# A streaming-encoder block on eight cores: last weight slot in three transfers, first inputs merged, and purposeless matmuls before the first key product

## The chip, the cores and the metric

The kernel runs on all 8 cores of one Trainium2 chip, written directly in Bass (every engine's instruction stream and every semaphore wait is written by hand). The cores do not talk to each other; each computes one chunk of 64 frames, and the time is the device time of the slowest core in microseconds. The kernel before takes 236.24 us (median of three runs).

## The reference, cut to what matters

```python
for layer in range(DEPTH):                       # DEPTH = 1
    a = _rmsnorm(h, norm_mix_pre[layer])
    proj = a @ w_in[layer]                       # 1024 x 7680
    q_a, k_a, v_a, q_r, k_r, v_r, g_r, gate_a, gate_r = jnp.split(proj, SPLIT_OFFSETS, axis=-1)
    o_a = _window_attention_with_sinks(q_a, k_a, v_a, attn_sinks[layer])
    o_r = _retention(q_r, k_r, v_r, g_r)
    mixed = jax.nn.sigmoid(gate_a) * o_a + jax.nn.sigmoid(gate_r) * o_r
    h = h + _rmsnorm(mixed @ w_out[layer], norm_mix_post[layer])
    f = _rmsnorm(h, norm_ffn_pre[layer])
    f = jnp.square(jax.nn.relu(f @ w_up[layer])) @ w_down[layer]
    h = h + _rmsnorm(f, norm_ffn_post[layer])
return h[:, CHUNK:]
```

`h` is 48 rows of padding, 16 meta tokens and 512 frames of 1024 numbers. The retention needs the keys of all earlier frames, so each core computes the rotated keys of up to 528 positions itself.

## The kernel before

**The work.** A core has 64 own rows, 64 rows of the chunk before, 16 meta rows and up to 384 older rows (`CTX` = 528 columns once turned). All weights, float32, are streamed from HBM once: `STEPS` is the hand-written order of the weight tiles of 128 x 1024 numbers (512 KB), two of which make a *slot* of 1 MB, one transfer. The order is the retention keys `K` (four heads, two steps each, between other projections), the projections `qr`, `kv`, `qa`, `g`, `ga`, `v`, `gr`, then the output projection `wo`, then `up` (four groups of eight) and `dn` (32 steps).

**The queue.** SyncE (SP) issues all transfers into one queue, slot after slot, into a ring of 12 places that grows later (`raw_hi`, `raw_krot`, `raw_late`). `load(slot)` first waits until TensorE has finished the slot that held the place. Before slot `KEYS_FREE` the queue's program waits for the last rotated keys (`sp.wait_ge(k_parts, RH)`) and then loads `decay` (L376).

**The start.** Ahead of the weights come `post_src` (norm weights), `first` (identity matrix, turned meta tokens, two columns of norm weights: 136 KB), four tiles `rows[i]` of 128 input rows (512 KB each) and `w_first`, the two key tiles of the first slot (512 KB each). `first_keys` on TensorE: two matmuls that spread `post` over the partitions (L1088), eight transposes each of row tiles 0 and 1 (`turn_rows`, L1080), then the key products (`key_product`, L1073). VectorE multiplies each turned half tile by the norm column (`weigh`, L677), ScalarE rounds it to fp32r (`xw_hi_part`, L475) and also rounds the weights (`first_weights`, L480; L459). ScalarE's order is `xw_hi_part(0,0)`, `(0,1)`, `(1,0)`, `first_weights(0)`, `xw_hi_part(1,1)`, `first_weights(1)`. Keys are in three passes (hi x hi, hi x lo, lo x hi).

**The end.** `by_side` computes the last steps of `gr`, `wo` and `dn` in two column sides: for the last `BY_SIDE[kind]` steps side 0 (columns 0 to 255 of each half) is done for all of them, then side 1. ScalarE squares each side for the norm (`row_squares`, L596), TensorE sums over the halves (L1033), VectorE and GpSimd form the factor (L808, L446), VectorE adds the residual in two halves of 256 columns (L908) and SP stores each (L380). `side_products` holds the wait for a slot: `if side == 0 and s % 2 == 0: pe.wait_ge(*arrival(s))`.

A float32 matmul stands in the trace as two records, an fp32r matmul or a transpose as one.

Of the kernel before, what the change touches and what calls it, by code (L numbers as in the profile page):

```python
# [6 lines left out]
F32 = mybir.dt.float32  # L7
# [28 lines left out]
STEP = 1024  # L36

# [14 lines left out]
BY_SIDE = {"gr": 6, "wo": 4, "dn": 2}  # L52
# [37 lines left out]
def hybrid_block(nc, small, w_first, x_rows, meta_rows, post_in, weights, cos_sin_in, decay_in, mask_in, out):  # L90
    ctx = ExitStack()
    with ctx:
# [15 lines left out]
        first = keep("first", [P, P + KT * META + 2 * KT])  # L108
        ident = first[:, 0:P]
        xm32 = first[:, P:P + KT * META].rearrange("p (f c) -> p f c", f=KT)  # L110
        cols = first[:, P + KT * META:].rearrange("p (n f) -> p n f", n=2)
# [10 lines left out]
        neg_half = keep("neg_half", [P, 2])  # L122
# [88 lines left out]
        first_landed, hi_ready, lo_ready, step_done = sem("first_landed"), sem("hi_ready"), sem("lo_ready"), sem("step_done")  # L211
        raw_landed = [sem(f"raw_landed{i}") for i in range(N_PLACES)]
        rows_landed = [sem(f"rows_landed{i}") for i in range(4)]
        small_landed, turned, first_hi = sem("small_landed"), sem("turned"), sem("first_hi")
# [53 lines left out]
        def arrival(s):  # L268

            place = SLOT_PLACE[s // 2]  # L270
            return (first_landed, 16) if s == 0 else (raw_landed[place], 16 * SLOT_PLACE[:s // 2 + 1].count(place))
# [12 lines left out]
        def xw32(i):  # L284
            return x_flat[:, D * i:D * (i + 1)].rearrange("p (f c) -> p f c", f=KT)

# [52 lines left out]
        @block.sync  # L339
        def _(sp):  # L340
            def load(slot):
                if SLOT_TENANT[slot] is not None:
                    sp.wait_ge(step_done, 2 * SLOT_TENANT[slot] + 2)
                if slot == KEYS_FREE:
                    sp.wait_ge(step_done, AT["K", 3, 1] + 1)
                if slot == SCORES_FREE:
                    sp.wait_ge(s_done, 4)
                if slot == MIXER_FREE:
                    sp.wait_ge(mx_ready, 4)
                sp.dma_start(raw_slot(slot).rearrange("p a c -> p (a c)"), weights[slot]).then_inc(raw_landed[SLOT_PLACE[slot]], 16)  # L350

            def load_rows(i):
                sp.dma_start(rows[:, i, :], x_rows[i]).then_inc(rows_landed[i], 16)
# [18 lines left out]
            for slot in range(RAW, N_SLOTS):  # L372
# [12 lines left out]
        def _(pool):  # L385
# [11 lines left out]
            def make_constants():  # L397
                pool.wait_ge(small_landed, 16)
# [44 lines left out]
            nc.gpsimd.tensor_tensor(head_rs, head_rs, neg_half[:], ALU.pow).then_inc(head_pow, 1)  # L443
# [6 lines left out]
        def _(act):  # L450
# [49 lines left out]
            def first_squares():  # L500
                act.wait_ge(xw_lo_ready, 4)
                squares(0, rows[:, 0, :], P, 0)
                squares(1, m_in[:], META, 4)
# [7 lines left out]
            def own_rows():  # L511
                for half in range(2):
                    last = nc.scalar.activation(x_own[half * Q:half * Q + Q, :], rows[OWN, 0, half * COLS:(half + 1) * COLS], ACT.Copy)
                last.then_inc(x_own_ready, 1)
# [18 lines left out]
            def rows_hi(i):  # L533
                if i == 0:
                    act.wait_ge(step_done, AT["K", 3, 1] + 1)
                nc.scalar.activation(r_hi[:, i, :], rows[:, i, :], ACT.Copy).then_inc(r_hi_ready, 1)
# [75 lines left out]
            act.wait_ge(small_landed, 16)  # L612
# [51 lines left out]
        def _(dve):  # L664
# [78 lines left out]
            def rows_lo(i):  # L743
                dve.wait_ge(r_hi_ready, i + 1)
                nc.vector.tensor_tensor(rows_low[:, i, :], rows[:, i, :], f32(r_hi[:, i, :]), ALU.subtract).then_inc(r_lo_ready, 1)
# [90 lines left out]
            dve.wait_ge(small_landed, 16)  # L836
# [75 lines left out]
        def _(pe):  # L912
# [164 lines left out]
            def turn_rows(i):  # L1077
                pe.wait_ge(rows_landed[i], 16)
                for f in range(KT):
                    last = nc.tensor.transpose(turned_ps(i)[:, f, :], rows[:, i, f * P:(f + 1) * P], ident)  # L1080
                    if f % 4 == 3:
                        last.then_inc(turned, 1)

            def first_keys():
# [90 lines left out]
            def side_products(s, step, side):  # L1175
# [155 lines left out]
def build():  # L1331
    nc = bass.Bass("TRN2", target_bir_lowering=False)
    shapes = {"small": (P, P + KT * META + 2 * KT), "w_first": (2, P, STEP), "x_rows": (4, P, D), "meta_rows": (META, D), "post_in": (2, P + 2 * COLS),
# [40 lines left out]
```

## Time and profile before

| what | value |
|---|---|
| time, three runs | 235.94, 236.24, 237.16 us |
| the profiled execution: its own time | 235.98 us |
| its span (slowest core, core 2) | 234.5 us |
| spans of cores 0 to 7 | 233.3, 234.3, 234.5, 229.1, 234.0, 232.2, 233.7, 231.3 us |
| TensorE busy, core 2 | 211.7 us, 90% of the span |
| bytes moved, core 2 | 73.19 MB, mean 312 GB/s |

The profiled execution's own time is 1.5 us above the longest span: what lies around the first and the last recorded instruction. It is 0.26 us under the median. Times inside the trace are counted from each core's own first instruction. A dash between shapes such as `128*64 128x256` is partitions x columns of the weights, then partitions x columns of the result. PEclk of 1.00 is the full clock of 2.4 GHz and 0.50 is 1.2 GHz; before the first record of the clock the column prints 1.00 whatever the clock was.

### The profile page before, as it was taken

What the parts mean: (1) busy time and instruction counts of PE and PEld (TensorE: products, weight loads), DVE (VectorE), ACT (ScalarE), POOL (GpSimd) and SP (SyncE); (2) the same over time, 40 slices, a digit from 0 to 9 for tenths busy, and PEclk for the clock granted to TensorE, in tenths of its full rate; (3) what the DMA queues carried; (4) which work ended last, traced back from release to release, by engine and by line L of the source; (5) the groups of instructions that cost most, each with busy time, mean ns of one, the idle gap of its engine ahead of it and who ended that gap; (6) DMA issues with size and microseconds to landing.
All of it is one profiled execution on the core that took longest, in us unless ns stands there. A gap on an engine that the chain in (4) does not pass through costs nothing.

```text
span 234.5 us, 3868 instructions; the slowest of 8 cores (229.1 to 234.5 us)
## 1 busy us (share of the span) xinstructions
PE 211.7 (90%) x1482; PEld 138.2 (59%) x1482; DVE 73.1 (31%) x117; ACT 56.8 (24%) x114; POOL 28.0 (12%) x43
## 2 busy tenths in 40 slices
PE   5469999999999999999999999999999999856671
PEld 1359959969864399353878775643333266544340
DVE  0196363073293020987402023124221121000003
ACT  2373172121147421695003221211110110000000
POOL 1010046060360500700000001000000000000000
PEclk9997999999999999999999999999999999999997
DMA  4999999999999996599999999999999999999931
GB/s 92 296 332 331 334 356 338 335 340 338 348 342 358 302 328 217 174 298 303 345 338 352 342 344 351 335 345 351 352 323 365 335 321 299 356 333 351 376 162 45
DMA packets 11142, 73.19 MB, mean 312 GB/s; under 512 B 1250, under 2 KB 1762, under 8 KB 2804
## 3 DMA queue, kind: packets, MB, share of 16 engines
q1 hardware_dynamic: 11124, 72.94, 92.0%
q8 instruction: 12, 0.20, 0.4%
q14 instruction: 6, 0.05, 0.1%
HBM read 72.68 MB, written 0.26 MB: 311 GB/s over the span
## 4 chain that ended last, share of the span: by engine, by line
PE 72%; DMA 17%; SPq 5%; DVE 2%; ACT 2%; issue 1%; POOLq 0%; DVEq 0%; ACTq 0%
PE ps L1172 22%; PE ps L1073 20%; DMA raw_late<-in_weights 14%; PE ps L1191 7%; SPq L350 4%; DMA rows<-in_x_rows 3%; PE ps L1161 3%; PE ps L1080 2%; PE ps L990 2%; PE ps L991 2%; PE ps L992 2%; PE ps L969 2%; PE ps L1152 1%; PE ps L1155 1%; PE ps L923 1%
## 5 line engine op out<-in xcount | busy, mean ns | idle before, releaser
L1191 PE MATMUL ps<-raw,ut 128*64 128x256 f32 x192 | 22.8, 382 | 8.0 <-DMA raw<-in_weights 8.0
L1172 PE MATMUL ps<-raw,xo 128*64 128x512 f32 x128 | 30.1, 601 | 0.0
L1191 PEld LDWEIGHTS ps<-raw,ut 128*64 128x64 f32 x192 | 14.7, 137 | 16.2 <-issue 12.0
L671 DVE TENSOR_TENSOR w_lo<-raw,w_hi 128x1024 fp32r<-128x1024 f32 x12 | 17.3, 1453 | 13.5 <-ACT w_hi L459 13.5
L1073 PE MATMUL ps<-xw_hi,w_hi 128*128 128x264 f32 x128 | 18.9, 300 | 1.9 <-ACT w_hi L480 1.7
L1073 PEld LDWEIGHTS ps<-xw_hi,w_hi 128*128 128x128 f32 x128 | 17.0, 197 | 5.0 <-issue 5.0
L1073 PE MATMUL ps<-xw_lo,w_hi 128*128 128x264 f32 x128 | 17.0, 285 | 0.0
L1073 PE MATMUL ps<-xw_hi,w_lo 128*128 128x264 f32 x128 | 16.9, 285 | 0.0
L459 ACT ACTIVATE w_hi<-raw 128x1024 fp32r<-128x1024 f32 x11 | 11.5, 1056 | 20.5 <-PE ps L1073 16.1
L1172 PE MATMUL ps<-raw,fx 128*64 128x512 f32 x72 | 16.4, 596 | 0.0
L1172 PEld LDWEIGHTS ps<-raw,xo 128*64 128x64 f32 x128 | 8.2, 136 | 13.7 <-issue 12.7
L1073 PEld LDWEIGHTS ps<-xw_hi,w_lo 128*128 128x128 f32 x128 | 16.2, 188 | 0.0
L1073 PEld LDWEIGHTS ps<-xw_lo,w_hi 128*128 128x128 f32 x128 | 16.1, 188 | 0.0
L708 DVE TENSOR_TENSOR krot<-ps,cos_sin 128x528 f32<-128x528 f32 x8 | 5.6, 702 | 24.3 <-PE ps L1073 24.3
L446 POOL TENSOR_TENSOR stat<-stat,neg_half 128x1 f32<-128x1 f32 x3 | 1.6, 541 | 88.3 <-DVE stat L808 88.3
L900 DVE TENSOR_TENSOR y<-ps,post 128x256 f32<-128x256 f32 x1 | 0.4, 425 | 34.6 <-ACT u_nat L596 34.6
L413 POOL TENSOR_TENSOR krot<-krot,k_part 128x528 f32<-128x528 f32 x4 | 5.3, 1318 | 47.7 <-DVE k_part L710 47.7
L1172 PEld LDWEIGHTS ps<-raw,fx 128*64 128x64 f32 x72 | 4.9, 136 | 8.9 <-issue 8.7
L596 ACT ACTIVATE u_nat<-ps 128x256 f32<-128x256 f32 x2 | 0.8, 385 | 38.4 <-PE ps L1191 38.4
L990 PE MATMUL ps<-p_hi,r_hi 128*128 128x256 f32 x32 | 9.4, 293 | 0.0
L415 POOL TENSOR_TENSOR krot<-krot,k_part 128x528 f32<-128x528 f32 x4 | 9.2, 2304 | 0.0
L1172 PE MATMUL ps<-raw_late,fx 128*64 128x512 f32 x40 | 9.2, 597 | 0.0
(188 smaller groups left out, 289.5 us busy)
## 6 DMA issues: line engine op xcount, KB each, us to landing
raw<-in_weights SPq DMA_DIRECT2D x52, 1024.0 KB, 20.4
raw_late<-in_weights SPq DMA_DIRECT2D x6, 1024.0 KB, 21.8
raw_krot<-in_weights SPq DMA_DIRECT2D x4, 1024.0 KB, 25.0
raw_hi<-in_weights SPq DMA_DIRECT2D x3, 1024.0 KB, 12.4
rows<-in_x_rows SPq DMA_DIRECT2D x4, 512.0 KB, 9.7
raw<-in_w_first SPq DMA_DIRECT2D x2, 512.0 KB, 10.2
cos_sin<-in_cos_sin SPq DMA_DIRECT2D x1, 528.0 KB, 12.5
decay<-in_decay SPq DMA_DIRECT2D x1, 528.0 KB, 7.5
```

What stands on the lines that cost most here:

```text
L350: sp.dma_start(raw_slot(slot).rearrange("p a c -> p (a c)"), weights[slot]).then_inc(raw_landed[SLOT_PLACE[slot]], 16)
L413: nc.gpsimd.tensor_tensor(krot[:, 2 * hd, :], krot[:, 2 * hd, :], k_part[:, 0], ALU.subtract)
L415: nc.gpsimd.tensor_tensor(krot[:, 2 * hd + 1, :], krot[:, 2 * hd + 1, :], k_part[:, 1], ALU.add).then_inc(krot_ready, 1)
L459: nc.scalar.activation(hi_of(s), raw_of(s), ACT.Copy).then_inc(hi_ready, 1)
L671: nc.vector.tensor_tensor(lo_of(s), raw_of(s), f32(hi_of(s)), ALU.subtract).then_inc(lo_ready, 1)
L708: nc.vector.tensor_tensor(krot[:, 2 * hd + e].rearrange("p (a c) -> p a c", a=2), key_ps[0], cos_sin[:, e].rearrange("p (a c) -> p a c", a ...
L969: last = mm(ps[u * Q:u * Q + Q, 4 + n, 0:HALF], qrot[:, f, :], krot[:, f, c * HALF:(c + 1) * HALF], start=e == 0, stop=e == 1)
L990: mm(pa_ps(f), r_hi[:, t, x], p_hi[:, t, :], start=t == 0 and f % 2 == 0, stop=False, skip_group_check=True)
L1073: last = mm(key_ps[part][:, n, :], wk[:, k * P:(k + 1) * P], x[:, k, n * HALF:(n + 1) * HALF], start=n_pass == 0 and k == 0, stop=n_pass = ...
L1161: last = mm(dst, pa[:, part, 2 * s_half + u, :], w[:, s_half * COLS + u * 256:s_half * COLS + u * 256 + 256], start=part == 0 and u == 0, ...
L1172: last = mm(bank(g)[half * Q:half * Q + Q], x[:, part, :], w[:, half * COLS:(half + 1) * COLS], start=s == FIRST[g], stop=s == LAST[g])
L1191: last = mm(dst[half * Q:half * Q + Q], x[:, part, :], w[:, at:at + 2 * P], start=s == FIRST[kind, idx], stop=s == LAST[kind, idx])
```

## The change

Five edits. (1) `first` and row tile 0 arrive in one transfer `head` of 128 x 1296 numbers; the constants are read from there. (2) The first key tile arrives in two transfers of 256 KB, each with a semaphore, and `first_weights(a)` waits for its half. (3) On TensorE three float32 matmuls of 128 columns on `post_src` are issued between the post spread and the transposes, and six of 128 x 128 by 128 on the identity between the transposes and the first key product; their results are never read. (4) The last slot arrives in three transfers, 512 KB and two of 256 KB (one for each column side of the last step, in rows of 1 KB), and only the last step is computed by side. (5) The last residual addition and the store are one instruction and one transfer each.

```diff
-BY_SIDE = {"gr": 6, "wo": 4, "dn": 2}
+BY_SIDE = {"gr": 6, "wo": 4, "dn": 1}
...
+        with ExitStack() as arriving:
+            head = arriving.enter_context(nc.sbuf_tensor("head", [P, HEAD + D], F32))
+        first = keep("first", [P, HEAD])
+        ident = head[:, 0:P]
...
-            sp.dma_start(first[:], small).then_inc(small_landed, 16)
-            load_rows(0)
+            sp.dma_start(head[:], head_in).then_inc(rows_landed[0], 16)
             load_rows(1)
-            sp.dma_start(raw[:, 0, 0, :], w_first[0]).then_inc(first_landed, 16)
+            for a in range(2):
+                sp.dma_start(raw[:, 0, 0, 512 * a:512 * a + 512], w_first[0][:, 512 * a:512 * a + 512]).then_inc(first_landed[a], 16)
             sp.dma_start(raw[:, 0, 1, :], w_first[1]).then_inc(raw_landed[0], 16)
...
-            for c in range(2):
-                sp.wait_ge(o_ready, c + 1)
-                sp.dma_start(out[:, 256 * c:256 * c + 256], y[:, 256 * c:256 * c + 256]).then_inc(stored, 16)
-            sp.wait_ge(stored, 16 * 2)
+            slot = N_SLOTS - 1
+            sp.wait_ge(step_done, 2 * SLOT_TENANT[slot] + 2)
+            sp.dma_start(raw_slot(slot)[:, 0, :], weights[slot][:, 0:STEP]).then_inc(raw_landed[SLOT_PLACE[slot]], 16)
+            for side in range(2):
+                sp.dma_start(raw_slot(slot)[:, 1, :].rearrange("p (h c) -> p h c", h=2)[:, :, SIDES[side]],
+                             weights[slot][:, STEP:].rearrange("p (h c) -> p h c", h=2)[:, :, SIDES[side]]).then_inc(last_landed[side], 16)
+            sp.wait_ge(o_ready, 1)
+            sp.dma_start(out, y[:]).then_inc(stored, 16)
+            sp.wait_ge(stored, 16)
...
             def first_weights(a):
-                act.wait_ge(*arrival(0))
+                act.wait_ge(first_landed[a], 16)
...
-            for c in range(2):
-                half = slice(256 * c, 256 * c + 256)
-                nc.vector.scalar_tensor_tensor(out=y[:, half], in0=y[:, half], scalar=row_rs[:, 2:3], in1=h[:, half], op0=ALU.mult, op1=ALU.add).then_inc(o_ready, 1)
+            nc.vector.scalar_tensor_tensor(out=y[:], in0=y[:], scalar=row_rs[:, 2:3], in1=h[:], op0=ALU.mult, op1=ALU.add).then_inc(o_ready, 1)
...
-                pe.wait_ge(small_landed, 16)
+                for _ in range(3):
+                    mm(ps[:, 1, 0:P], post_src[:, 0:P], post_src[:, P:2 * P], start=True, stop=True)
                 for i in range(2):
                     turn_rows(i)
+                for _ in range(6):
+                    mm(ps[:, 1, 0:P], ident, ident, start=True, stop=True)
...
+                if s == N_STEPS - 1:
+                    pe.wait_ge(last_landed[side], 16)
```

TensorE's stream at its start, the kernel before (`first` holds the identity, each row is an instruction and its count):

```order
L1088 MATMUL ps<-post_src 128x512 x2
L1080 MATMUL ps<-first,rows 128x128 x16
L1073 MATMUL ps<-xw_hi,w_hi 128x264 x16
L1080 MATMUL ps<-first,rows 128x128 x16
L1073 MATMUL ps<-xw_lo,w_hi 128x264 x16
```

The same place of TensorE's stream now, with row tile 0 in `head`:

```order
L1099 MATMUL ps<-post_src 128x512 x2
L1102 MATMUL ps<-post_src 128x128 x3
L1091 MATMUL ps<-head 128x128 x8
L1091 MATMUL ps<-head,rows 128x128 x8
L1106 MATMUL ps<-head 128x128 x6
L1084 MATMUL ps<-xw_hi,w_hi 128x264 x16
L1091 MATMUL ps<-head,rows 128x128 x16
L1084 MATMUL ps<-xw_lo,w_hi 128x264 x16
```

Three and six matmuls have come in, before and behind the transposes of tiles 0 and 1; nothing else there has moved.

TensorE's end with its waits, before (`raw_landed15` is the last slot's place):

```order
L1191 MATMUL ps<-raw,ut 64x256 [waits raw_landed4]
L1191 MATMUL ps<-raw,ut 64x256 x7
L1191 MATMUL ps<-raw_late,ut 64x256 [waits raw_landed15]
L1191 MATMUL ps<-raw_late,ut 64x256 x7
L1033 MATMUL ps<-stat,const 128x1 [waits y_sq,both_ready]
```

And now:

```order
L1207 MATMUL ps<-raw,ut 64x256 [waits raw_landed4]
L1207 MATMUL ps<-raw,ut 64x256 x7
L1207 MATMUL ps<-raw_late,ut 64x256 [waits raw_landed15]
L1207 MATMUL ps<-raw_late,ut 64x256 x3
L1207 MATMUL ps<-raw_late,ut 64x256 [waits last_landed0]
L1207 MATMUL ps<-raw_late,ut 64x256
L1207 MATMUL ps<-raw_late,ut 64x256 [waits last_landed1]
L1207 MATMUL ps<-raw_late,ut 64x256
L1044 MATMUL ps<-stat,const 128x1 [waits y_sq,both_ready]
```

The eight matmuls of the last slot are the same eight, now behind three waits: four, two and two.

## Rows read from the trace of the kernel before

**Rows 1.** The page: 40 slices of the span, core 2.

```profile
PEclk9997999999999999999999999999999999999997
DMA  4999999999999996599999999999999999999931
```

**Rows 2.** The chain that ended last, core 2: start us, us, what.

```profile
1.90 7.62 DMA rows<-in_x_rows
...
194.53 32.26 DMA raw_late<-in_weights
...
226.92 1.96 PE ps L1191 x16
228.96 0.38 ACT u_nat L596
```

**Rows 3.** Windows of core 2: busy us by engine, PEclk, DMA share, GB/s.

```profile
90.00:95.00 5.00, 5.00 (x38) 4.00 (x39) 1.11 (x2) 1.25 (x2) 0.00 (x0) 1.00 0.29 116
95.00:100.00 5.00, 5.00 (x52) 2.06 (x50) 5.00 (x9) 2.73 (x4) 4.64 (x4) 1.00 0.69 217
```

**Rows 4.** The same windows of core 3.

```profile
90.00:95.00 5.00, 5.00 (x50) 2.08 (x52) 4.81 (x6) 3.90 (x4) 3.34 (x2) 1.00 0.84 311
95.00:100.00 5.00, 5.00 (x34) 2.28 (x32) 4.58 (x9) 3.50 (x9) 1.37 (x3) 1.00 0.97 359
```

**Rows 5.** The issue of `decay` on cores 2, 4 and 3.

```profile
L376 SPq DMA_DIRECT2D decay<-in_decay x1: 328/328/328, 96.6 to 96.6; - x1
...
L376 SPq DMA_DIRECT2D decay<-in_decay x1: 328/328/328, 94.4 to 94.4; - x1
...
L376 SPq DMA_DIRECT2D decay<-in_decay x1: 328/328/328, 92.9 to 92.9; - x1
```

**Rows 6.** TensorE's start on core 2: start us, us, instruction, count, idle before.

```profile
2.79 3.75 PE L1088 MATMUL ps<-post_src 2*128 2x512 f32 x4 [2.79 <-DMA post_src<-in_post_in]
9.65 3.65 PE L1080 MATMUL ps<-first,rows 128*128 128x128 f32 x16 [3.11 <-DMA rows<-in_x_rows]
14.74 0.72 PE L1073 MATMUL ps<-xw_hi,w_hi 128*128 128x264 f32 x4 [1.44 <-ACT w_hi L480]
15.68 0.72 PE L1073 MATMUL ps<-xw_hi,w_hi 128*128 128x264 f32 x4 [0.22 <-ACT w_hi L480]
```

**Rows 7.** TensorE's start on core 3.

```profile
6.54 3.65 PE L1080 MATMUL ps<-first,rows 128*128 128x128 f32 x16
11.63 3.98 PE L1073 MATMUL ps<-xw_hi,w_hi 128*128 128x264 f32 x16 [1.44 <-ACT w_hi L480]
15.41 2.04 PE L1080 MATMUL ps<-first,rows 128*128 128x128 f32 x16
17.21 2.07 PE L1073 MATMUL ps<-xw_lo,w_hi 128*128 128x264 f32 x15
```

**Rows 8.** Windows of core 2 around the first key products.

```profile
13.20:16.60 3.40, 1.54 (x9) 1.09 (x9) 3.24 (x6) 3.14 (x5) 0.51 (x2) 1.00 1.02 345
16.60:20.00 3.40, 3.37 (x15) 3.40 (x16) 1.62 (x3) 0.00 (x0) 0.00 (x0) 0.50 1.01 338
20.00:24.00 4.00, 4.00 (x36) 4.00 (x35) 3.99 (x6) 2.35 (x4) 0.00 (x0) 1.00 0.99 334
```

**Rows 9.** TensorE on core 1, whose first product waits longest.

```profile
7.55 3.79 PE L1080 MATMUL ps<-first,rows 128*128 128x128 f32 x16 [1.02 <-DMA rows<-in_x_rows]
13.60 3.98 PE L1073 MATMUL ps<-xw_hi,w_hi 128*128 128x264 f32 x16 [2.27 <-ACT w_hi L480]
```

**Rows 10.** The end of core 2 in order of time.

```profile
224.63 1.95 PE L1191 MATMUL ps<-raw,ut 128*64 128x256 f32 x16 [1.04 <-DMA raw<-in_weights]
...
231.40 0.88 DVE L908 SCALAR_TENSOR_TENSOR y<-y,stat,h 128x256 f32<-128x256 f32 x2 [0.48 <-POOL stat L446]
231.95 0.82 SPq L380 DMA_DIRECT2D out<-y  x2
```

**Rows 11.** The page's list of transfers: KB each, median us to landing.

```profile
out<-y SPq DMA_DIRECT2D x2, 128.0 KB, 1.7
```

More of the change, by code:

```diff
@@ L36 @@
 STEP = 1024
+HEAD = P + KT * META + 2 * KT
 STEPS = []
@@ L87, with hybrid_block @@
 STAT_COL = {"recent": 0, "old": 1, "meta": 4}
-def hybrid_block(nc, small, w_first, x_rows, meta_rows, post_in, weights, cos_sin_in, decay_in, mask_in, out):
+def hybrid_block(nc, head_in, w_first, x_rows, meta_rows, post_in, weights, cos_sin_in, decay_in, mask_in, out):
     ctx = ExitStack()
@@ L107, in hybrid_block @@
         both, fold_m = const[:, 0:P], const[0:M_PACK, P:P + META]
[L108 to L111, printed above, removed]
         warm = keep("warm", [P, 4])
@@ L121, in hybrid_block @@
         row_ms, row_rs = stat[:, 32:37], stat[:, 37:40]
-        neg_half = keep("neg_half", [P, 2])
+        neg_half = keep("neg_half", [P, 8])
+        with ExitStack() as arriving:
+            head = arriving.enter_context(nc.sbuf_tensor("head", [P, HEAD + D], F32))
+        first = keep("first", [P, HEAD])
+        ident = head[:, 0:P]
+        xm32 = head[:, P:P + KT * META].rearrange("p (f c) -> p f c", f=KT)
+        cols = head[:, P + KT * META:HEAD].rearrange("p (n f) -> p n f", n=2)
         mixer = ExitStack()
@@ L209, in hybrid_block @@
         ps = ctx.enter_context(nc.psum_tensor("ps", [P, 8, COLS], F32))
-        first_landed, hi_ready, lo_ready, step_done = sem("first_landed"), sem("hi_ready"), sem("lo_ready"), sem("step_done")
+        first_landed = [sem(f"first_landed{a}") for a in range(2)]
+        hi_ready, lo_ready, step_done = sem("hi_ready"), sem("lo_ready"), sem("step_done")
         raw_landed = [sem(f"raw_landed{i}") for i in range(N_PLACES)]
         rows_landed = [sem(f"rows_landed{i}") for i in range(4)]
-        small_landed, turned, first_hi = sem("small_landed"), sem("turned"), sem("first_hi")
+        last_landed = [sem(f"last_landed{side}") for side in range(2)]
+        turned, first_hi = sem("turned"), sem("first_hi")
         meta_landed, trig_landed, late_landed, post_landed = (sem(n) for n in ("meta_landed", "trig_landed", "late_landed", "post_landed"))
@@ L270, in arrival @@
             place = SLOT_PLACE[s // 2]
-            return (first_landed, 16) if s == 0 else (raw_landed[place], 16 * SLOT_PLACE[:s // 2 + 1].count(place))
+            return (raw_landed[place], 16 * SLOT_PLACE[:s // 2 + 1].count(place))
         def split_count(s):
@@ L285, in xw32, with row_tile @@
             return x_flat[:, D * i:D * (i + 1)].rearrange("p (f c) -> p f c", f=KT)
+        def row_tile(i):
+            return rows[:, i, :] if i else head[:, HEAD:]
         def turned_ps(i):
@@ L371, in _ @@
             sp.dma_start(late_in[:], mask_in).then_inc(late_landed, 16)
-            for slot in range(RAW, N_SLOTS):
+            for slot in range(RAW, N_SLOTS - 1):
                 if slot == KEYS_FREE:
@@ L501, in first_squares @@
                 act.wait_ge(xw_lo_ready, 4)
-                squares(0, rows[:, 0, :], P, 0)
+                squares(0, head[:, HEAD:], P, 0)
                 squares(1, m_in[:], META, 4)
@@ L512, in own_rows @@
                 for half in range(2):
-                    last = nc.scalar.activation(x_own[half * Q:half * Q + Q, :], rows[OWN, 0, half * COLS:(half + 1) * COLS], ACT.Copy)
+                    last = nc.scalar.activation(x_own[half * Q:half * Q + Q, :], head[OWN, HEAD + half * COLS:HEAD + (half + 1) * COLS], ACT.Copy)
                 last.then_inc(x_own_ready, 1)
@@ L535, in rows_hi @@
                     act.wait_ge(step_done, AT["K", 3, 1] + 1)
-                nc.scalar.activation(r_hi[:, i, :], rows[:, i, :], ACT.Copy).then_inc(r_hi_ready, 1)
+                nc.scalar.activation(r_hi[:, i, :], row_tile(i), ACT.Copy).then_inc(r_hi_ready, 1)
             def rows_pack():
@@ L744, in rows_lo @@
                 dve.wait_ge(r_hi_ready, i + 1)
-                nc.vector.tensor_tensor(rows_low[:, i, :], rows[:, i, :], f32(r_hi[:, i, :]), ALU.subtract).then_inc(r_lo_ready, 1)
+                nc.vector.tensor_tensor(rows_low[:, i, :], row_tile(i), f32(r_hi[:, i, :]), ALU.subtract).then_inc(r_lo_ready, 1)
             def rows_pack_lo():
@@ L1079, in turn_rows @@
                 for f in range(KT):
-                    last = nc.tensor.transpose(turned_ps(i)[:, f, :], rows[:, i, f * P:(f + 1) * P], ident)
+                    last = nc.tensor.transpose(turned_ps(i)[:, f, :], row_tile(i)[:, f * P:(f + 1) * P], ident)
                     if f % 4 == 3:
@@ L1332, in build @@
     nc = bass.Bass("TRN2", target_bir_lowering=False)
-    shapes = {"small": (P, P + KT * META + 2 * KT), "w_first": (2, P, STEP), "x_rows": (4, P, D), "meta_rows": (META, D), "post_in": (2, P + 2 * COLS),
+    shapes = {"head": (P, HEAD + D), "w_first": (2, P, STEP), "x_rows": (3, P, D), "meta_rows": (META, D), "post_in": (2, P + 2 * COLS),
               "weights": (N_SLOTS, P, 2 * STEP), "cos_sin": (P, 2, CTX),
@@ L1368 @@
         rows[2 * Q + OLD - n_old:] = frames[0:n_old]
-        given = {**shared, "x_rows": rows.reshape(4, P, D), **tables(core, sinks)}
+        given = {**shared, "head": np.ascontiguousarray(np.concatenate([small, rows[0:P]], axis=1)), "x_rows": np.ascontiguousarray(rows[P:].reshape(3, P, D)), **tables(core, sinks)}
         maps.append({f"in_{n}": a for n, a in given.items()})
```

12 lines of the change are left out of this document (6 added, 6 removed).

## The prediction

> **What bounds the kernel now.** I read four views in this order.
>
> First the page's slices [rows 1]: the transfer engines are full from the second slice to the end, except for a dip about 90 us in. TensorE's clock has one dip, in the third slice. So there are two phases with a joint between them.
>
> Second, the chain that ended last [rows 2]. It begins with the row tiles of the start and then runs through TensorE; its second half is one transfer, the last slot's, issued at 194.53 us and landed at 226.79 us. Behind it stands one slot's work on TensorE (226.92 to 228.88), then the norm and the store.
>
> Third, the windows at the dip. On core 2 the transfer engines are used 0.29 and 0.69 of the time from 90 to 95 and 95 to 100 us [rows 3]: 3.55 + 1.55 = 5.1 us idle. On core 3 it is 0.84 and 0.97, so 0.95 us idle [rows 4]. What ends the idleness is `decay` and the slots behind it, issued once the last keys are rotated: 96.6 us on core 2, 94.4 us on core 4, 92.9 us on core 3 [rows 5]. After this the queue never runs dry. The rest of the stream is therefore a block of fixed length, and a core that reaches this point x earlier should end nearly x earlier, as long as there is idleness left to take away.
>
> Fourth, the start, as everything before the joint is a chain on TensorE. Core 2 begins its transposes at 9.65 and its first key product at 14.74 us [rows 6]; core 3 at 6.54 and 11.63 [rows 7]. The distance is 5.09 us on both. From the first product to `decay` it is 96.6 - 14.74 = 81.9 us on core 2 and 92.9 - 11.63 = 81.3 us on core 3. So a core's first product time fixes its joint to some tenths.
>
> **The clock at the start.** On core 2 the granted clock fell to 0.50 from 16.60 to 20.00 us, after a stretch (13.20 to 16.60) in which TensorE was busy 1.54 of 3.40 us, mostly idle between transposes and first product [rows 8]. On core 3 sixteen first products took 3.98 us, 0.25 us each, and the fifteen from 17.21 took 2.07, 0.14 each [rows 7]: these too began at the lower level. So in both cases about 4 us of products run at 1.2 GHz and would take about 2 us at 2.4 GHz. The Trainium skill, page "TensorE: Matmul & The Clock Gate", section "What's actually happening", says that an idle array falls to 1.2 GHz and a busy one is raised to 2.4 GHz, and that for modelling the ramp is less than 1% of a typical kernel; the trace's 2 us of 234.5 agree with both.
>
> **The start, part by part.** One transposed tile costs 3.65 / 16 = 0.23 us per record of 128 columns at the start, and the post spread 3.75 / 4 = 0.94 us per record of 512 columns, again 0.23 us per 128 [rows 6]. The three matmuls on `post_src` are six records: 1.4 us. TensorE is free of the post spread at 6.54 us, so the transposes can't begin before 7.9 us. That is 1.4 us later on core 3, 0.4 us later on core 1 (7.55 now [rows 9]), and no loss on core 2, whose tile lands late. `head` is issued one issue earlier than tile 0 was, 0.82 / 2 = 0.41 us [rows 10], and has the same bytes ahead of it, so core 2 begins at about 9.2 us if the same thing holds it up.
>
> The six matmuls on the identity are twelve records: 12 x 0.23 = 2.7 us at the lower clock, 1.4 us at the full one. They fill the hole between the transposes and the first product, 5.09 - 3.65 = 1.44 us wide [rows 6, 7]. At the full clock they fit it; at the lower clock they push the first product back by 1.3 us. Which it is depends on when the clock is raised, and that differs by core: core 2's was raised before its products began [rows 8], core 3's about when its second transposes ran [rows 7]. With TensorE busy without a break from 2.8 us, I take the rise halfway, inside the fillers: first product at 7.9 + 5.09 + 0.5 = 13.5 us, between 13.0 and 14.3.
>
> The other half of the first weights no longer holds the first product. On core 1 the first product waits 2.27 us, ended by the rounding of the weights [rows 9], instead of the 1.44 us of core 3: 0.83 us of it is the landing. A half tile of 256 KB and one issue less bring that to nothing. Before, the products then go through in steps of 0.94 us for four (14.74, 15.68) as ScalarE delivers them [rows 6], so of the 2 us that the full clock offers, some 0.9 us are lost to that pace: 1.1 us gained. From first product to `decay` I count 81.3 - 1.1 + 0.2 = 80.4 us, the 0.2 for products that still start low.
>
> Joint: 13.5 + 80.4 = 93.9 us (93.2 to 94.9). Core 2 gains 2.7 us, core 4 (94.4) 0.5 us, core 3 (92.9) loses 1.0 us. VectorE and ScalarE behind this have a hole too: VectorE is busy 1.62 of the 3.40 us to 20.00 and 3.99 of the next 4.00 [rows 8], so more than about 2 us could not be taken up.
>
> **What reaches the slowest core.** The span is the longest of eight. Core 2 (234.5) would fall to 231.8 and core 1 (234.3) by 1.2 (its first product comes from 13.60 to about 13.5 us and its products gain from the full clock: 0.1 + 1.1), but core 4 stands at 234.0 with only 0.5 to gain. The longest becomes about 233.5: 0.9 us off 234.5. Ends between 0 (a late `head` or a late rise of the clock on one of the long cores) and 2.0 (all joints near 93.2).
>
> **The end, part by part.** Before, the last slot's sixteen records take 1.96 us after landing [rows 2]. Split in three, only four of them wait for the last byte. But TensorE is not waiting long there: the slot before starts at 224.63 and is busy until 226.58 [rows 10], so it stands idle only 0.34 us before 226.92. Records follow each other pipelined at 0.11 us (1.95 less the length of one, over fifteen), so an unbroken row saves 226.92 - 224.63 - 16 x 0.11 = 0.5 us. That, and not the 1.5 us that twelve records less would suggest, is the gain on core 2. Against it: ScalarE squares side 0 and side 1 one after the other, 0.38 us and a read of the sum for each [rows 2], and side 0 now ends only 0.45 us before side 1: 0.1 us lost. The two residual halves of 0.88 us become one of about 0.7, and the second store's issue need not wait for the first [rows 10]: 0.2 us gained. Sum for the end: 0.6 us, ends 0.2 and 1.2.
>
> A rule speaks against this edit. In this case's rows two stores of 128 KB, issued 0.41 us apart, both land about 1.7 us after their issue [rows 10, 11]: small transfers overlap and don't queue up their latencies. The Trainium skill, page "DMA: Bandwidth & Descriptors", section "Rules for kernel authors", wants many small transfers merged into one large one, of 1 MiB for the best bandwidth; by it the last slot would land later. The rows of the stores speak for at most a few tenths, and TensorE's backlog covers them.
>
> **Sum.** Against the profiled execution: 235.98 - 0.9 - 0.6 = 234.5 us. The median of the runs is 0.26 us above it; I put the measured time at 234.6 us. What a measurement can tell from no change is about 0.5%, 1.2 us.
>
> **Rivals.**
> (a) The start brings the slowest core nothing: transposes held up by 0.4 to 1.4 us and fillers at the lower clock take what the clock gives. For: cores 4 and 3 lose as much as they gain. Against: cores 1 and 2, the longest, gain in every reading. Time: 235.98 - 0.6 = 235.4, with a small gain 235.1.
> (b) The fillers hold the first product back: on a core whose `head` lands as late as core 2's tile, transposes begin at 9.65, end at 13.3, and twelve records at the lower clock last until 16.0 us, 1.3 us after today's 14.74. This decides if the clock is not raised before 13.3 us on such a core, and then the products begin low as well. Time: 235.98 + 1.3 - 0.6 = 236.7; above 237.4, the bound for slower, only if `head` lands 0.7 us later still.
> (c) The last slot lands later in three pieces. If the pieces' latencies added (1.7 us each against one, rows 11), the last would land up to 3.4 us later: 235.98 - 0.9 + 3.4 - 0.5 = 238. Against it stand the two stores that overlap.
> (d) The joint moves 1:1 but the cores share memory, and the idle time that core 2 gives up was speed for the others. Then the stream lengthens and the gain at the joint is halved: 235.98 - 0.45 - 0.6 = 234.9, inside my own range.
>
> **How the numbers follow.** Forecast with (d), 233.2 to 235.05 us: 0.58. (a): 0.26. (b): 0.11, of which 0.04 is slower by over 0.5%. (c): 0.05, of which 0.03 is slower. Faster by over 0.5% (below 235.05): 0.58; within 0.5%: 0.35; slower (above 237.4): 0.07. The range is 233.0 to 236.6: it leaves out gains over 3 us and the worse half of (b) and (c).
>
> **What would show it.** Right: first L1084 product between 13.0 and 14.3 us on all cores, sixteen of them in less than 3.6 us; PEclk without 0.50 behind it; `decay` issued at 93.2 to 94.9 us with the spread between the cores under 2 us; less idleness from 90 to 100 us; the last slot's records directly behind the slot before; store issued once. Wrong: a first product after 14.7 us, a `decay` issue at 94.4 or later on most cores with the spans unchanged, or a last landing that doesn't follow the joint.

## The result, and the profile after

| what | before | changed |
|---|---|---|
| ratio of the times, with its 95% interval | 1 | 0.9939 [0.9915, 0.9963] |
| median of the undisturbed executions, their number | 235.62 us (13) | 234.33 us (6) |
| executions left out of it, some 11 us longer | 1 of 14 | 8 of 14 |
| the profiled execution: its own time | 235.98 us | 233.67 us |
| its longest span | 234.5 us (core 2) | 232.1 us (core 0) |
| spans of cores 0 to 7 | 233.3, 234.3, 234.5, 229.1, 234.0, 232.2, 233.7, 231.3 us | 232.1, 230.0, 231.2, 231.1, 231.5, 230.7, 231.7, 231.7 us |
| issue of `decay`, mean of the cores, and ends | 94.4 us (92.9 to 96.6) | 93.2 us (93.1 to 93.3) |

The change gains 0.6%, 1.3 us between the two medians. The executions left out had cores 0 and 1 at a granted clock of about 0.87, as had 74 of 102 executions of all the kernels here with matmuls on the identity and 28 of 122 of those without, for a cause that no run shows; where a kernel's profile is one of them, only its cores 2 to 7 are read.

The slices of the page (core 0), which answer to [rows 1]: the clock's dip in the third slice is gone, and so is the dip of the transfers at 90 us.

```profile
PEclk9999999999999999999999999999999999999998
DMA  5999999999999999999999999999999999999931
```

TensorE's start on core 0: start us, busy us, instruction, count, and in brackets the idle time before it with what ended it. It answers to [rows 6, 7].

```profile
2.76 3.75 PE L1099 MATMUL ps<-post_src 2*128 2x512 f32 x4 [2.76 <-DMA post_src<-in_post_in]
6.30 1.48 PE L1102 MATMUL ps<-post_src 2*128 2x128 f32 x6
7.71 1.97 PE L1091 MATMUL ps<-head 128*128 128x128 f32 x8
9.47 1.91 PE L1091 MATMUL ps<-head,rows 128*128 128x128 f32 x8
11.18 1.87 PE L1106 MATMUL ps<-head 128*128 128x128 f32 x12
12.83 0.72 PE L1084 MATMUL ps<-xw_hi,w_hi 128*128 128x264 f32 x4
13.77 0.72 PE L1084 MATMUL ps<-xw_hi,w_hi 128*128 128x264 f32 x4 [0.22 <-ACT w_hi L493]
14.72 1.22 PE L1084 MATMUL ps<-xw_hi,w_hi 128*128 128x264 f32 x8 [0.23 <-ACT w_hi L472]
15.77 1.91 PE L1091 MATMUL ps<-head,rows 128*128 128x128 f32 x16
```

And the same of core 5, where the six matmuls take longest:

```profile
11.21 2.75 PE L1106 MATMUL ps<-head 128*128 128x128 f32 x12
13.63 2.32 PE L1084 MATMUL ps<-xw_hi,w_hi 128*128 128x264 f32 x16
15.79 1.91 PE L1091 MATMUL ps<-head,rows 128*128 128x128 f32 x16
```

The reader is to see three things. No core waits for its first tile any more: the eight start their transposes between 7.71 and 7.88 us (6.46 to 9.65 before). TensorE is never idle from 2.8 us to the first product, and the twelve records of the six matmuls, 0.23 us each at first, speed up inside their group on every core but core 5: they take 1.65 to 2.75 us over the cores, where all at the lower clock would be 2.7. And sixteen first products now take 2.3 us on core 5, and on core 0 3.1 us with two waits of 0.2 us for ScalarE, instead of 3.98 [rows 7]. On both cores the second transposes begin at the same time, 15.77 and 15.79 us, though the first products began 0.8 us apart.

The issue of `decay`, on cores 2, 0 and 1, answers to [rows 5]:

```profile
L384 SPq DMA_DIRECT2D decay<-in_decay x1: 328/328/328, 93.1 to 93.1; - x1
L384 SPq DMA_DIRECT2D decay<-in_decay x1: 328/328/328, 93.2 to 93.2; - x1
L384 SPq DMA_DIRECT2D decay<-in_decay x1: 328/328/328, 93.3 to 93.3; - x1
```

Windows of core 2 at the dip (busy us and counts of TensorE, its loads, VectorE, ScalarE and GpSimd, then PEclk, DMA share, GB/s), which answer to [rows 3]:

```profile
90.00:95.00 5.00, 5.00 (x52) 2.20 (x52) 4.60 (x6) 3.90 (x4) 3.14 (x2) 1.00 0.77 275
95.00:100.00 5.00, 5.00 (x32) 2.16 (x31) 4.58 (x9) 3.30 (x8) 1.59 (x3) 1.00 0.98 299
```

The idle transfer time here falls from 5.1 us to (1 - 0.77 + 1 - 0.98) x 5 = 1.25 us.

The end of core 0 in order of time answers to [rows 2, 10]:

```profile
222.68 1.95 PE L1207 MATMUL ps<-raw,ut 128*64 128x256 f32 x16 [1.60 <-DMA raw<-in_weights]
...
224.43 1.93 PE L1207 MATMUL ps<-raw_late,ut 128*64 128x256 f32 x16
226.07 0.39 ACT L609 ACTIVATE u_nat<-ps 128x256 f32<-128x256 f32 x1 [39.49 <-PE ps L1207]
...
226.45 0.39 ACT L609 ACTIVATE u_nat<-ps 128x256 f32<-128x256 f32 x1
...
227.18 0.58 PE L1044 MATMUL ps<-stat,const 128*128 128x1 f32 x4 [0.82 <-ACT u_nat L609]
...
228.87 0.75 DVE L919 SCALAR_TENSOR_TENSOR y<-y,stat,h 128x512 f32<-128x512 f32 x1 [0.48 <-POOL stat L459]
229.70 0.36 SPq L393 DMA_DIRECT2D out<-y  x1
```

The last slot's sixteen records follow the slot before in one row, 1.75 us behind its start, where [rows 10, 2] had 2.29 us between the two (224.63 and 226.92). On cores 1 and 2 the last slot is still waited for, by 0.3 and 0.2 us; here core 1:

```profile
222.36 2.00 PE L1207 MATMUL ps<-raw_late,ut 128*64 128x256 f32 x16 [0.31 <-DMA raw_late<-in_weights]
```

The last part is slower. The single store of 256 KB lands 2.2 us after its issue on core 0 (2.0 to 2.2 over the cores, mean 2.1), each of the two before in 1.7 to 1.8 [rows 11]:

```profile
DMA to landing us min/median/max: 2.2/2.2/2.2
```

### The profile page after: what moved, and what is told of

It is laid out like the page before. It is cut to its first block, busy times and chain, and to the rows that moved or that the text cites. A ratio compares the mean times of both kernels' runs of the same rounds, so it can differ in the third digit from the quotient of the medians.

```text
span 232.1 us, 3904 instructions; the slowest of 8 cores (230.0 to 232.1 us)
## 1 busy us (share of the span) xinstructions
PE 212.4 (91%) x1500; PEld 140.0 (60%) x1500; DVE 73.0 (31%) x116; ACT 56.7 (24%) x114; POOL 28.0 (12%) x43
## 4 chain that ended last, share of the span: by engine, by line
PE 74%; DMA 15%; SPq 4%; DVE 2%; ACT 2%; issue 1%; POOLq 0%; ACTq 0%; DVEq 0%
PE ps L1186 22%; PE ps L1084 20%; DMA raw<-in_weights 14%; PE ps L1207 8%; SPq L358 4%; PE ps L1175 3%; PE ps L1001 2%; PE ps L1091 2%; PE ps L1002 2%; PE ps L1003 2%; PE ps L1099 2%; PE ps L980 2%; PE ps L1166 1%; PE ps L1169 1%; PE ps L934 1%
## 5 line engine op out<-in xcount | busy, mean ns | idle before, releaser
L1084 PE MATMUL ps<-xw_hi,w_hi 128*128 128x264 f32 x128 | 18.0, 290 | 0.4 <-ACT w_hi L472 0.2
L1084 PEld LDWEIGHTS ps<-xw_hi,w_hi 128*128 128x128 f32 x128 | 16.2, 188 | 3.2 <-issue 3.2
L1084 PE MATMUL ps<-xw_hi,w_lo 128*128 128x264 f32 x128 | 16.9, 285 | 0.0
```

The costliest lines, as they stand in the source:

```text
L1084: last = mm(key_ps[part][:, n, :], wk[:, k * P:(k + 1) * P], x[:, k, n * HALF:(n + 1) * HALF], start=n_pass == 0 and k == 0, stop=n_pass = ...
```

## The experiments

Four distances are read in each of the kernels below, as means over the cores: T, the first transpose; from T to the issue of `decay` (the start's compute); from `decay` to the sum's matmul behind the last slot (the stream); from that matmul to the end of the span (norm and store). Before they are 7.40, 87.0, 133.6 and 4.77 us; changed 7.76, 85.4, 133.1 and 4.92 us. Their changes add up to the mean span's: +0.36 - 1.60 - 0.46 + 0.15 = -1.55 us, 232.80 to 231.25.

### The purposeless matmuls out, in, and one group at a time

```diff
-                for _ in range(3):
-                    mm(ps[:, 1, 0:P], post_src[:, 0:P], post_src[:, P:2 * P], start=True, stop=True)
...
-                for _ in range(6):
-                    mm(ps[:, 1, 0:P], ident, ident, start=True, stop=True)
```

**The changed kernel without both groups.** 

> The changed kernel without the three and the six purposeless matmuls; transfers and end as changed. Theory of the prediction (the joint, the issue of decay, sets the time and the fillers move it by way of the clock): the first key product comes at 11.5 to 14 us, spread over the cores as head and the first weights land; sixteen first products take about 4 us again (0.25 us each); decay is issued at 93 to 96 us with a spread of 2 us or more between the cores; time against the changed kernel 0.5 to 1.5 us longer. Rival (the merged and split transfers made the start even, the fillers do nothing): decay within 0.3 us of 93.2 us on all cores, time as the changed kernel within 0.4 us.

Measured: 0.9958 [0.9935, 0.9981] of before. First products begin at 11.56 to 13.08 us, earlier than with the fillers, and the sixteen take 3.5 to 4.1 us; T to `decay` is 87.0 us as before the change, `decay` is issued at 92.8 to 94.9 us (mean 93.9). The ratio is 0.2%, 0.4 us, above the changed kernel's, inside both intervals; the mean span is 0.6 us longer (231.86 against 231.25). TensorE on core 2:

```profile
7.05 1.94 PE L1091 MATMUL ps<-head 128*128 128x128 f32 x8 [0.53 <-DMA head<-in_head]
9.20 1.94 PE L1091 MATMUL ps<-head,rows 128*128 128x128 f32 x8 [0.21 <-DMA rows<-in_x_rows]
12.58 4.09 PE L1084 MATMUL ps<-xw_hi,w_hi 128*128 128x264 f32 x16 [1.44 <-ACT w_hi L493]
16.47 1.94 PE L1091 MATMUL ps<-head,rows 128*128 128x128 f32 x16
```

The hole of 1.44 us before the first product is back, and the products are back at 0.26 us each. They begin 0.45 us earlier than in the changed kernel's core 2 and end 0.8 us later (16.67 against 14.70 + 1.21 = 15.91 us).

**The kernel before with both groups added and nothing else.** 

> The kernel before with the three and the six purposeless matmuls alone. Theory: most of the gain at the joint comes from them: first product at 12.9 to 14.3 us where the row tile lands by 7.9 us, later where it lands late; sixteen first products in under 3 us where the clock is up; decay at 93.2 to 95.5 us, time 0.5 to 1.2 us under the kernel before. Rival (the transfers did it): no gain, or a loss on cores whose row tile lands late, decay at 95 to 97 us there.

Measured: 0.9973 [0.9947, 0.9999], from four executions; first products at 12.85 to 13.47 us, T to `decay` 85.5 us, `decay` at 93.1 to 93.8 us (mean 93.3, against 94.4). Nearly the whole gain at the joint is there with the fillers alone, 1.1 of 1.2 us. It is worth 0.27% or 0.6 us to the time, though the interval's upper end, 0.9999, only just excludes no gain; the mean span falls by 0.85 us, from 232.80 to 231.95.

**Only the three on `post_src`** (the group of six out). 

> The changed kernel with the three matmuls on the post source, without the six on the identity. Theory (it is the filled hole between the transposes and the first product that brings the clock): transposes from 7.7 us, first product at 12.8 to 13.0 us, granted clock 0.50 again behind it on most cores, decay at 94.2 to 95.3 us, the latest of all; time 0.5 to 1.5 us over the changed kernel. Rival (the longer activity ahead is what counts): decay at 93.2 us.

Measured: 0.9978 [0.9951, 1.0005], 0.4% above the changed kernel's, with intervals that overlap; T to `decay` 86.9 us, `decay` at 93.8 to 95.5 us. TensorE on core 2, and its windows (columns as above):

```profile
9.51 1.83 PE L1091 MATMUL ps<-head,rows 128*128 128x128 f32 x8
12.87 0.72 PE L1084 MATMUL ps<-xw_hi,w_hi 128*128 128x264 f32 x4 [1.52 <-ACT w_hi L493]
13.80 0.73 PE L1084 MATMUL ps<-xw_hi,w_hi 128*128 128x264 f32 x4 [0.21 <-ACT w_hi L493]
14.75 2.10 PE L1084 MATMUL ps<-xw_hi,w_hi 128*128 128x264 f32 x8 [0.22 <-ACT w_hi L472]
16.65 2.56 PE L1091 MATMUL ps<-head,rows 128*128 128x128 f32 x16
```

```profile
13.00:16.50 3.50, 3.06 (x16) 2.69 (x17) 2.95 (x5) 1.61 (x3) 0.00 (x0) 0.72 1.03 333
16.50:20.00 3.50, 3.50 (x26) 3.50 (x26) 2.19 (x3) 1.26 (x2) 0.00 (x0) 0.79 1.01 324
```

The clock had risen before the hole: the second eight transposes take 1.83 us (1.91 to 1.94 in the rows above, at the lower level), and the first four products run at 0.18 us each. Then, behind a stretch that held an idle 1.5 us, it falls: the granted clock is 0.72 and 0.79 in the two windows, and the last eight products take 2.10 us where the changed kernel's took 1.21. So it is the six matmuls in the hole that keep the clock; the three ahead of the transposes alone don't do it. The Trainium skill, page "TensorE: Matmul & The Clock Gate", section "What's actually happening", has an idle array lowered to 1.2 GHz and a busy one raised to 2.4; these rows agree, and the 0.6 us that the fillers are worth are 0.3% of the kernel, inside the less than 1% that it gives for the ramp.

**Only the six on the identity** (the group of three out). 

> The changed kernel without the three matmuls on the post source; the six on the identity stay. Theory: transposes start at 6.3 to 7.4 us again where head has landed, the first product comes 0 to 1 us earlier, but the clock rises later or falls again on some cores (the array has a hole before the transposes), so decay is issued at 92.6 to 94.5 us with more spread; time within 0.5 us of the changed kernel. Rival (the three only cost time): first product 11.6 to 12.8 us with the clock up, decay 91.9 to 92.6 us, 0.5 us faster at most, since only 0.2 to 1.5 us of idle transfer time are left.

Measured: 0.9918 [0.9889, 0.9947]; T at 6.44 to 7.31 us, first products at 11.55 to 13.46, T to `decay` 85.8 us, `decay` at 92.0 to 93.4 us (mean 92.7; four cores at 92.0 to 92.3). Core 1:

```profile
6.57 1.97 PE L1091 MATMUL ps<-head 128*128 128x128 f32 x8
8.33 1.92 PE L1091 MATMUL ps<-head,rows 128*128 128x128 f32 x8
10.04 2.19 PE L1104 MATMUL ps<-head 128*128 128x128 f32 x12
11.98 1.37 PE L1084 MATMUL ps<-xw_hi,w_hi 128*128 128x264 f32 x8
```

The transposes are those of core 0 above, 1.15 us earlier. The three matmuls hold up the transposes on every core whose `head` has landed, by 0.9 us in the mean. They buy back 0.4 us of this, as the mean distance from T to `decay` is 85.4 us with them and 85.8 without; it is 86.0 to 86.3 us on the four cores whose transposes waited for `head` (from 7.07 us on) and 85.4 to 85.7 on the four whose did not, so only where there is a hole do they give anything back. The mean joint gains 0.5 us by leaving them out. In the ratio that is 0.2%, inside the intervals of both.

**Twenty instead of six on the identity.** 

> The changed kernel with twenty instead of six matmuls on the identity: fourteen more, twenty-eight records of about 0.115 us at the full clock, so the first product comes 3.0 to 3.4 us later (at 16.0 to 16.8 us). Theory (all cores' joint moves the end one to one): decay at 96.2 to 96.7 us on all cores, time 2.6 to 3.3 us over the changed kernel. Rival (shared memory gives the time back, the stream's own rate sets the end): time less than 1.5 us over the changed kernel.

```diff
-                for _ in range(6):
+                for _ in range(20):
                     mm(ps[:, 1, 0:P], ident, ident, start=True, stop=True)
```

Measured: 1.0072 [1.0032, 1.0113], from three executions; on core 0 the forty records keep TensorE until 16.9 us:

```profile
11.39 5.75 PE L1106 MATMUL ps<-head 128*128 128x128 f32 x40
16.90 2.20 PE L1084 MATMUL ps<-xw_hi,w_hi 128*128 128x264 f32 x16
```

`decay` goes out at 94.8 to 96.3 us (96.2 to 96.7 expected), mean 95.6: 2.4 us later than changed. From the first product to it are 79.4 us on every core, for no product waits for ScalarE now. The mean span is 233.4 against 231.25, 2.1 us longer; the profiled execution 236.32 against 233.67, 2.65 us; the ratio is 1.3%, 3.1 us, above that of the changed kernel. In the mean over the cores a later joint comes out at the end nearly one for one, with `decay` to the sum at 132.9 against 133.1 us. Half of it, as rival (d) has it, would be 1.2 us. Rival (d) speaks of an earlier joint; there the fillers alone brought 0.85 us of mean span for 1.1 us at the joint.

### The end alone, and its parts

**The kernel before with the new end** (edits 4 and 5). 

> The kernel before with the new end alone (last slot in three transfers, last step by side, one residual addition, one store). Theory: 0.6 us faster than the kernel before (0.2 to 1.2), start and joint as before (first product 11.6 to 14.7 us, decay 92.9 to 96.6 us). Rival: 1.5 us faster.

Its edit is the change's diff from `BY_SIDE` and from the last slot's transfers on, without `head`, the half tiles and the fillers. Measured: 0.9979 [0.9962, 0.9996]; `decay` to the sum 132.8 us against 133.6, and the sum to the end 4.83 against 4.77. Its start is that of the kernel before, and still its mean joint is 94.0 us where that had 94.4: without the fillers 0.4 us lie between two executions.

**The changed kernel with the old end.** 

> The changed kernel with the end of the kernel before: last slot in one transfer, its two steps by side, residual and store in two halves. Theory: TensorE's backlog hides most of the split, so the end costs only 0.6 us more than in the changed kernel (from last product row to end of span); the start is untouched (decay at 93.1 to 93.3 us). Rival (the last slot's records wait for the last byte, the split saves their time): 1.3 to 1.7 us more. Against the kernel before: 0.8 to 1.2 us faster by the theory.

The reverse edit. No ratio came of it. Cores 2 to 7: `decay` at 93.1 to 93.9 us, so the joint does not hang on the end; `decay` to the sum 133.8 us (changed, same cores: 133.2), the sum to the end 4.80 (4.94).

**The changed kernel with the last slot in one transfer, but the single store.** 

> The changed kernel with the last slot again in one transfer and its two steps by side; the one residual addition and the one store are kept. Theory: TensorE's backlog hides most of the split, so its records run on for 0.3 to 0.6 us longer from the same joint; 0.2 to 0.6 us slower than the changed kernel. Rival: 1.0 to 1.5 us slower.

```diff
-BY_SIDE = {"gr": 6, "wo": 4, "dn": 1}
+BY_SIDE = {"gr": 6, "wo": 4, "dn": 2}
...
-            for slot in range(RAW, N_SLOTS - 1):
+            for slot in range(RAW, N_SLOTS):
...
-            slot = N_SLOTS - 1
-            sp.wait_ge(step_done, 2 * SLOT_TENANT[slot] + 2)
-            sp.dma_start(raw_slot(slot)[:, 0, :], weights[slot][:, 0:STEP]).then_inc(raw_landed[SLOT_PLACE[slot]], 16)
-            for side in range(2):
...
-                if s == N_STEPS - 1:
-                    pe.wait_ge(last_landed[side], 16)
```

Measured: 0.9966 [0.9928, 1.0004], from two executions, and 133.2 us from `decay` to the sum on cores 2 to 7, the same as the changed kernel's. In the time this run tells nothing apart: its interval holds both the changed kernel's 0.9939 and a loss of the whole end. Its rows do show what the split does. The last two slots on core 2:

```profile
221.29 1.95 PE L1199 MATMUL ps<-raw,ut 128*64 128x256 f32 x16 [0.94 <-DMA raw<-in_weights]
223.76 1.95 PE L1199 MATMUL ps<-raw_late,ut 128*64 128x256 f32 x16 [0.52 <-DMA raw_late<-in_weights]
```

From the start of the slot before the last to the sum's matmul it is 5.2 to 6.1 us on these cores, mean 5.5, against 4.5 to 5.1, mean 4.7, in the changed kernel and 5.1 to 5.8, mean 5.3, before. That the whole from `decay` is equal all the same is since the slot before the last began 0.9 us sooner in this profile, 127.7 us behind `decay` against 128.6; whether the split delays that slot or this is spread between executions is open.

**The slot before the last in two transfers as well.** 

> The changed kernel with the slot before the last also in two transfers of 512 KB, one for each step. Theory (what is left at the end is TensorE's backlog from the moment the slot before the last lands): its first step starts about 1 us earlier, the last records end 0.3 to 0.7 us earlier, bounded by the last byte; 0.3 to 0.6 us faster than the changed kernel. Rival (the landing of the last byte, not the backlog, holds the end; more pieces land later): no gain or up to 0.5 us slower.

```diff
-            for slot in range(RAW, N_SLOTS - 1):
+            for slot in range(RAW, N_SLOTS - 2):
...
+            slot = N_SLOTS - 2
+            sp.wait_ge(step_done, 2 * SLOT_TENANT[slot] + 2)
+            for a in range(2):
+                sp.dma_start(raw_slot(slot)[:, a, :], weights[slot][:, a * STEP:(a + 1) * STEP]).then_inc(prev_landed if a else raw_landed[SLOT_PLACE[slot]], 16)
...
+                if side == 0 and s == N_STEPS - 3:
+                    pe.wait_ge(prev_landed, 16)
```

Measured: no ratio (two executions count, 233.72 and 234.54 us); cores 2 to 7 have 133.0 us from `decay` to the sum (132.0 to 134.0) against 133.2, and a mean span of 231.2 against 231.3. No gain that these rows could show, and none excluded.

**The changed kernel once more.** 

> The changed kernel itself once more, on the chip on which the next three run. Both theories: 0.989 to 0.997 of the kernel before; decay at 93.1 to 93.4 us.

Measured: no ratio; cores 2 to 7 repeat the distances: `decay` at 93.1 to 93.3 us, 133.1 us to the sum, 4.89 to the end. So the means of six cores repeated within 0.1 us, and the evenness of the joint is no chance of one execution.

**The changed kernel with two residual halves and two stores** (edit 5 undone). 

> The changed kernel with the residual addition and the store in two halves of 256 columns again. Theory from the traces (the one store of 256 KB takes 2.4 us from issue to the end, the second of two 128 KB stores 2.05 us): from the sum's matmul to the end of the span 4.75 us instead of 4.9 us, so 0.1 to 0.2 us less. Rival (the prediction's: one store saves 0.2 us): 5.1 us, 0.2 us more.

```diff
-            sp.wait_ge(o_ready, 1)
-            sp.dma_start(out, y[:]).then_inc(stored, 16)
+            for c in range(2):
+                sp.wait_ge(o_ready, c + 1)
+                sp.dma_start(out[:, 256 * c:256 * c + 256], y[:, 256 * c:256 * c + 256]).then_inc(stored, 16)
...
-            nc.vector.scalar_tensor_tensor(out=y[:], in0=y[:], scalar=row_rs[:, 2:3], in1=h[:], op0=ALU.mult, op1=ALU.add).then_inc(o_ready, 1)
+            for c in range(2):
+                half = slice(256 * c, 256 * c + 256)
+                nc.vector.scalar_tensor_tensor(out=y[:, half], in0=y[:, half], scalar=row_rs[:, 2:3], in1=h[:, half], op0=ALU.mult, op1=ALU.add).then_inc(o_ready, 1)
```

Measured: 0.9929 [0.9900, 0.9957], from three executions; in the time it is not to be told from the changed kernel's 0.9939. Core 0, span 231.8 us:

```profile
227.04 0.58 PE L1047 MATMUL ps<-stat,const 128*128 128x1 f32 x4 [0.83 <-ACT u_nat L610]
...
228.74 0.88 DVE L922 SCALAR_TENSOR_TENSOR y<-y,stat,h 128x256 f32<-128x256 f32 x2 [0.48 <-POOL stat L460]
229.29 0.83 SPq L394 DMA_DIRECT2D out<-y  x2
```

```profile
DMA to landing us min/median/max: 1.7/1.7/1.7
```

From the sum to the end it is 4.76 us (4.71 to 4.80 over the cores), against 4.92 (4.77 to 5.08). Over all kernels the two stores give 4.75 to 4.80 us and the single one 4.82 to 4.94. The first of the two is issued at 229.29, 2.25 us behind the sum's matmul (the single one 2.52), the second at 229.7. The single store is issued 0.15 us earlier than the second of the two and takes about 0.35 us longer to land (a mean of 2.1 against 1.7 to 1.8 over the cores). By these two figures 0.2 us would be lost; 0.16 is what the spans show. The Trainium skill, page "DMA: Bandwidth & Descriptors", section "Rules for kernel authors", wants many small transfers coalesced into one large one; for these two of 128 KB at the end of a kernel the measurement decides against it, by 0.1 to 0.15 us of the trace.

**Six on the identity alone, and two stores.** 

> The changed kernel without the three matmuls on the post source and with two stores: the version to which the experiments point. Decay at 92.0 to 93.5 us; 0.2 to 0.8 us under the changed kernel, held back by the transfers, which have under 1 us of idleness left at the joint. Rival (nothing left to win at the joint): within 0.2 us of the changed kernel.

Measured: 0.9890 [0.9846, 0.9935], from two executions (233.92 and 233.07 us), the lowest ratio here; on cores 2 to 7 `decay` at 91.9 to 93.5 us, the sum to the end 4.76 us, spans of 228.7 to 231.1 us. By the point values it beats the changed kernel by 0.5%, 1.2 us, more than was expected, but the intervals overlap; that it is faster than the kernel before is shown.

## Why the prediction held, point by point, and where it missed

**What bounds the kernel: held in the mean.** The block behind `decay` has a mean of 132.8 to 133.9 us in the kernels of which all cores are read, while the mean joint moved over 2.9 us (92.7 to 95.6). For a single core it is no block of fixed length: it is 131.5 to 134.7 us before and 131.9 to 134.0 changed, so cores whose joints lie within 0.2 us end up to 2.1 us apart. The twenty matmuls showed the joint's mean effect to be near one for one and not halved, so rival (d) falls.

**Transposes at 7.9 us: held** (7.71 to 7.88). The core whose tile landed late was to begin at 9.2 us and did not, since `head` was there in time on every core of this execution. I had taken the late landing for a trait of core 2; in no other profile read here, that of the new end on the old start among them, do the transposes begin later than 8.11 us. So part of core 2's gain is no effect of the change.

**First product between 13.0 and 14.3 us: nearly.** It is 12.83 to 13.63 us, on cores 0, 4 and 7 just under the range: there the six matmuls cost nothing, on core 5 they cost 0.8 us. The rise of the clock inside this group is where I had put it. Products in 2.3 to 3.1 us, no 0.50 of the clock behind them: held. From first product to `decay` it is 79.6 to 80.4 us against 80.4. One row I had read wrongly on the way: not all of core 2's first products had run at 1.2 GHz. The first eight took 0.72 us for four, as on core 0 now, and low were the next eight and part of the transposes behind:

```profile
16.63 2.10 PE L1073 MATMUL ps<-xw_hi,w_hi 128*128 128x264 f32 x8 [0.23 <-ACT w_hi L459]
```

**The joint at 93.9 us: at the lower of its ends, forecast 0.7 us too late.** It is 93.2 us in the mean (93.1 to 93.3, with an end of 93.2 forecast), and the spread is 0.2 us where I allowed 2. The reason is in the rows of cores 0 and 5: a first product that comes early is held by ScalarE, which delivers the rounded weights in steps of 0.94 us, and one that comes 0.8 us later is not, so both cores start their second transposes at 15.8 us. I had charged the cores for a late rise of the clock, and ScalarE's pace covered it; the twenty matmuls, behind which no product waits for ScalarE, bear this out. The distance that is fixed is the one from the transposes to `decay`, 85.35 to 85.55 us on all eight cores, not the one from the first product.

**0.9 us for the slowest core: held as a size.** The medians lie 1.29 us apart. The end has 0.3 us of this by the distances (0.46 - 0.15) and 0.5 us by the ratio of the new end alone (0.21%), which leaves 0.8 to 1.0 us for the start. The profiled execution shows more (235.98 to 233.67 us), but it is the fastest of its six. Of the start's part 0.6 us come from the fillers alone, by their ratio. What is left is 0.2%, the new end with merged first transfers (0.9958) against the new end alone (0.9979); it is inside the intervals of both, so what edits 1 and 2 bring by themselves is not shown. That the time forecast, 234.6 us, is met to 0.3 us is in part luck: it started from a median of 236.24 us over three executions, where thirteen have 235.62, and that made up for a gain smaller than forecast.

**TensorE's backlog at the end: held.** A row without a break on most cores, 0.46 us on the way from `decay` to the sum where I had 0.5 - 0.1, or 0.7 us if the way is counted from the start of the slot before the last (5.3 to 4.7 us), and not the 1.5 us of twelve records. The three pieces did not land late: rival (c) falls by the new end's 0.9979, whose interval lies below 1.

**The store: missed, and this is the step that failed.** The sum's term "0.2 us gained" for one residual addition and one store is a loss of 0.15 us in this profile (0.1 to 0.15 over the runs). The addition was sized well (0.75 us against 0.88, about 0.7 forecast). What I left out is that the price of a store grew with its bytes, 2.0 to 2.2 us to landing instead of 1.7, and that the first half no longer went out 0.4 us ahead. The row with 1.7 us for 128 KB was in front of me, and I used it only against rival (c). With this the end is worth 0.3 us by the distances rather than 0.6, and the change 1.3 us rather than 1.5.

**Rival (a)** needed transposes held up and fillers at the lower clock to take what the clock gives. The first did happen, 0.9 us on average over the kernel with the six alone, and the second on one core in eight (core 5, 2.75 us) and in part on three others (2.23 to 2.50 us on cores 1, 3 and 6); yet the joint gained on seven cores and lost 0.4 us on core 3 alone (92.9 to 93.3). **Rival (b)** needed a late `head`, which did not come; its mechanism is real, as the twenty matmuls show, where the first product at 15.4 to 16.9 us made the kernel slower than before.

## What to carry to other kernels

Where TensorE waits a microsecond or two for the first operands and its clock is being raised, a few matmuls in that very hole keep it up, as many as fit the hole and no more; here they bring 0.3%, to be weighed against the counts in the section on the result. Matmuls ahead of work that could already run delay it by more than they give back (0.9 against 0.4 us here). Measure from the event that all cores share (here the first transpose to the joint) and look for the engine whose pace absorbs a delay before charging it. Price a last store by its own bytes: two halves, the first of them sent early, ended 0.1 us sooner than one whole.

## What the runs showed of the hardware that was not expected

The clock, once up, was lost again: in the kernel with three matmuls alone core 2's first products ran at 0.18 us each, and from 13.0 to 20.0 us the granted clock was 0.72 and 0.79, behind a gap of 1.5 us. A store of 256 KB in one transfer took 2.0 to 2.3 us from issue to landing and one of 128 KB 1.7 to 1.9 us, also when two of them were under way 0.4 us apart. And eight cores came to the same point of the program at 93 us within 0.2 us of each other, once none of them waited for its first tile.
